# Half of the native fp32 tiles of a gated convolution's C and U products as split pieces

## What was changed

Tiles 0 and 2 of the four native tiles of a stage become narrow split tiles, in stages 1 to 7 (14 of the 32 tiles). Their weights go through the same split buffers as the wide pieces, in two halves. TensorE multiplies the high weights with both halves of x at once (144 columns, a high and a low part of 72), into two places of the PSUM bank, and the low weights with the high half of x (72 columns). `x1_split` now holds the halo columns too, low halos and low own columns ahead of the high ones. VectorE adds the second place to the first (`add_rest`), for which U is now copied out of PSUM by ScalarE (`u_copy`), as C was. A tile's slot is free for the next load once VectorE has made its low half, not once TensorE has multiplied it.

```diff
+NARROW = (0, 2)
+HALOS = Q - OWN
...
+def is_narrow(stage, i):
+
+    return stage > 0 and i in NARROW
+
+
+def split_order():
+
+    order = []
+    for w in range(W_END):
+        for piece in range(PIECES):
+            order += [(("wide", w, piece), half) for half in range(2)]
+            stage = w - W_IN1
+            if 0 <= stage < STAGES * (D // WIDE) and is_narrow(stage, piece):
+                order += [(("n", stage, piece), half) for half in range(2)]
+    return order
...
             def wait_used(what):
 
                 kind, g, i = what
-                if kind == "wide":
-                    sp.wait_ge(w_lo, HALVES * g + 2 * i + 2)
+                if (what, 1) in SPLIT_AT:
+                    sp.wait_ge(w_lo, SPLIT_AT[what, 1] + 1)
...
-                nc.scalar.copy(x1_both[:, tiles, 0:OWN], x1g[:, tiles, 0:OWN]).then_inc(x1_hi, 1)
+                nc.scalar.copy(x1_both[:, tiles, Q:2 * Q], x1g[:, tiles, :]).then_inc(x1_hi, 1)
...
+            def u_copy(j):
+                act.wait_ge(n_done, natives_done(STAGES * j + U, GROUP - 1))
+                wait(act, cu_ready, j)
+                nc.scalar.copy(un[:, :, :], native_tiles(U)).then_inc(u_moved, 1)
...
+                    if (("n", w - W_IN1, i // 2), 1) in SPLIT_AT and i % 2 == 1:
+                        for half in range(2):
+                            w_high(SPLIT_AT[("n", w - W_IN1, i // 2), half])
...
                         if i == 3:
                             move_low(STAGES * j + stage, w - 1, BANKS_OWN[stage])
-                            if stage == C:
-                                c_copy(j)
+                            (c_copy, u_copy)[stage](j)
...
+            def add_rest(to, kind, done):
+
+                own, halos = of_narrow(to[:, :, 0:OWN]), of_narrow(to[:, :, OWN:Q])
+                rest_own, rest_halos = narrow_rest(kind)
+                nc.vector.tensor_tensor(own, rest_own, own, ALU.add)
+                nc.vector.tensor_tensor(halos, rest_halos, halos, ALU.add).then_inc(done, 1)
...
             def times_u(j):
 
-                dve.wait_ge(n_done, GROUP * (STAGES * j + U + 1))
+                dve.wait_ge(u_moved, j + 1)
+                add_rest(un, U, un_ready)
+                dve.wait_ge(un_ready, j + 1)
                 dve.wait_ge(c_ready, j + 1)
...
+                    if (("n", w - W_IN1, i // 2), 1) in SPLIT_AT and i % 2 == 1:
+                        for half in range(2):
+                            w_low(SPLIT_AT[("n", w - W_IN1, i // 2), half])
...
+                if is_narrow(stage, i):
+                    for kt in range(KT):
+                        n = SPLIT_AT[("n", stage, i), kt // (KT // 2)]
+                        at = kt % (KT // 2)
+                        if at == 0:
+                            pe.wait_ge(w_lo, n + 1)
+                        wide_high, wide_low = (part[:, n % SPLITS, P * at:P * (at + 1)] for part in (wh, wl))
+                        nc.tensor.matmul(narrow_tile(stage, i), wide_high, x1_both[:, kt, :].rearrange("p (a n) -> p a n", a=2), start=kt == 0, stop=False,
+                                         skip_group_check=True)
+                        last = nc.tensor.matmul(native_tile(stage, i), wide_low, x1_both[:, kt, Q:2 * Q], start=False, stop=kt == KT - 1, skip_group_check=True)
+                        if at == KT // 2 - 1:
+                            last.then_inc(w_used, 1)
+                    return
...
-                    wide_own(w, i, BANKS_OWN[kind], x1_both)
+                    wide_own(w, i, BANKS_OWN[kind], lambda kt: x1_both[:, kt, HALOS:Q + OWN])
```

More of the change, by code:

```diff
@@ L158, with split_of, split_end, natives_done @@
 BEFORE = [[m for m in range(n) if SLOT_OF[m] == SLOT_OF[n]] for n in range(len(LOADS))]
+def is_narrow(stage, i):
[9 more added lines that the diff above has]
+    return order
+SPLIT = split_order()
+SPLIT_AT = {what: n for n, what in enumerate(SPLIT)}
+def split_of(w, i):
+    return SPLIT_AT[("wide", w, i // 2), i % 2]
+def split_end(w):
+    return split_of(w, HALVES - 1) + 1
+def natives_done(stage, i):
+    return sum(not is_narrow(*tile) for tile in [(s, m) for s in range(stage) for m in range(GROUP)] + [(stage, m) for m in range(i + 1)])
 def wait(engine, semaphore, value):
@@ L187, in trunk @@
         with ExitStack() as layer1:
-            x1_both = sb("x1_split", [P, KT, 2 * OWN], F32R, layer1)
-            f = sb("f", [P, GROUP, BLOCKS, BLOCK], F32, layer1)
+            x1_both = sb("x1_split", [P, KT, 2 * Q], F32R, layer1)
             x1g = sb("x1_gained", [P, KT, Q], F32, layer1)
@@ L246, in trunk @@
             cu = sb("cu", [P, GROUP, BLOCKS, SPAN], F32, second)
+            f = sb("f", [P, GROUP, BLOCKS, BLOCK], F32, second)
+            un = sb("u_native", [P, GROUP, Q], F32, second)
         sb("weighed", [P, 3 * ZS + HEADS * Q + D])
@@ L276, in trunk @@
         n_done, c_ready, rs_diag, rs_spread, rs_copied = (sem(n) for n in ("n_done", "c_ready", "rs_diag", "rs_spread", "rs_copied"))
+        c_whole, u_moved, un_ready = sem("c_whole"), sem("u_moved"), sem("un_ready")
         low_moved, low_added, out_ready = sem("low_moved"), sem("low_added"), sem("out_ready")
@@ L301, in wait_landed, with low_part, raw_part, native_tile @@
             engine.wait_ge(landed[SLOT_OF[n]], 16 * (len(BEFORE[n]) + 1))
[L303 to L307, removed]
+        def low_part(engine, n):
+            return engine.tensor_tensor(wl[:, n % SPLITS, :], raw_part(n), wh[:, n % SPLITS, :].bitcast(F32), ALU.subtract)
+        def raw_part(n):
+            what, half = SPLIT[n]
+            return slot(what)[:, PART * half:PART * (half + 1)]
+        def native_tile(stage, i):
+            return ps[:, BANKS_NATIVE[stage % STAGES], Q * (len(NARROW) + i):Q * (len(NARROW) + i + 1)]
+        def native_tiles(kind):
+            return by_head(ps[:, BANKS_NATIVE[kind], Q * len(NARROW):Q * len(NARROW) + GQ])
+        def narrow_tile(stage, i):
+            n = NARROW.index(i)
+            columns = ps[:, BANKS_NATIVE[stage % STAGES], 0:Q * (GROUP + len(NARROW))].rearrange("p (x n) -> p x n", n=Q)
+            return columns[:, n:len(NARROW) + i + 1:len(NARROW) + i - n, :]
+        def narrow_rest(kind):
+            rest = by_head(ps[:, BANKS_NATIVE[kind], 0:Q * len(NARROW)], len(NARROW))
+            return (rest[:, :, HALOS:Q], rest[:, :, 0:HALOS])
+        def of_narrow(a):
+            return a[:, NARROW[0]:NARROW[-1] + 1:NARROW[1] - NARROW[0], :]
         def by_head(a, heads=GROUP):
@@ L342, in wait_used @@
                 else:
-                    sp.wait_ge(n_done, GROUP * g + i + 1)
+                    sp.wait_ge(n_done, natives_done(g, i))
             def source(what):
@@ L395, in w_high @@
             def w_high(n):
[L397 to L400, removed]
+                what, half = SPLIT[n]
+                if half == 0:
+                    wait_landed(act, what)
+                if n == len(SPLIT) - 1:
                     act.wait_ge(end_landed, 16)
                 wait(act, w_used, n - SPLITS + 1)
-                nc.scalar.copy(wh[:, n % SPLITS, :], raw_part(w, i)).then_inc(w_hi, 1)
+                nc.scalar.copy(wh[:, n % SPLITS, :], raw_part(n)).then_inc(w_hi, 1)
             def root(chain, rows, width):
@@ L562, in x1_high @@
                 tiles = slice(GROUP * m, GROUP * (m + 1))
-                nc.scalar.copy(x1_both[:, tiles, 0:OWN], x1g[:, tiles, 0:OWN]).then_inc(x1_hi, 1)
+                nc.scalar.copy(x1_both[:, tiles, Q:2 * Q], x1g[:, tiles, :]).then_inc(x1_hi, 1)
             def move_low(n, w, bank):
-                act.wait_ge(w_used, HALVES * (w + 1) - (END_HALVES if w == W_END - 1 else 0))
+                act.wait_ge(w_used, split_end(w) - (END_HALVES if w == W_END - 1 else 0))
                 act.wait_ge(*((low_added, n) if n > 0 else (x1_summed, D // WIDE)))
@@ L575, in c_copy @@
             def c_copy(j):
-                act.wait_ge(n_done, GROUP * (STAGES * j + C + 1))
+                act.wait_ge(n_done, natives_done(STAGES * j + C, GROUP - 1))
                 wait(act, cu_ready, j)
-                nc.scalar.copy(cs[:, :, :], by_head(ps[:, BANKS_NATIVE[C], 0:GQ])).then_inc(cs_ready, 1)
+                nc.scalar.copy(cs[:, :, :], native_tiles(C)).then_inc(cs_ready, 1)
+            def u_copy(j):
+                act.wait_ge(n_done, natives_done(STAGES * j + U, GROUP - 1))
+                wait(act, cu_ready, j)
+                nc.scalar.copy(un[:, :, :], native_tiles(U)).then_inc(u_moved, 1)
             def f_high(j):
@@ L586, in _ @@
                     if w > W_OUT0 or i >= SPLITS:
-                        w_high(HALVES * w + i)
+                        w_high(split_of(w, i))
+                    if (("n", w - W_IN1, i // 2), 1) in SPLIT_AT and i % 2 == 1:
+                        for half in range(2):
+                            w_high(SPLIT_AT[("n", w - W_IN1, i // 2), half])
                     if W_OUT0 < w <= W_IN1 and i == 3:
@@ L616, in w_low @@
```

(37 more changed lines are left out.)

## The computation

```python
def short_conv_mixer(xn, w_in, conv_w, conv_b, w_out):
    b_gate, c_gate, u, gate = jnp.split(xn @ w_in, 4, axis=-1)
    cu = c_gate * u
    y = lax.conv_general_dilated(cu, conv_w[:, None, :], window_strides=(1,),
                                 padding=[(CONV_WIDTH - 1, 0)],
                                 dimension_numbers=('NWC', 'WIO', 'NWC'),
                                 feature_group_count=SC_WIDTH) + conv_b
    return (b_gate * y * jax.nn.silu(gate)) @ w_out

def reference(...):
    for i in range(DEPTH):
        xn = rmsnorm(x, norm_g[i])
...
        x = x + y.astype(x.dtype)
    return x
```

## The kernel as it stood

| | before |
|---|---|
| time, median of 3 runs | 645.0 us (644.78 to 645.45) |
| time of the profiled execution | 645.1 us |
| its span, slowest of 8 cores | 643.3 us |
| TensorE busy | 622.5 us (97%) |
| VectorE busy | 341.0 us (53%) |
| ScalarE busy | 295.6 us (46%) |
| DMA | 178.65 MB, mean 278 GB/s |
| native tiles of layer 1 (L1189) | 1024 records, 32 a tile |
| splits of layer 1 and what follows (L403, L304) | 1.05 and 1.22 us each |

### Its profile

One profiled execution on the slowest core, in us unless ns is written; L12 is line 12 of the kernel. 1 busy time (PEld: TensorE's weight loads), 2 busy tenths in 40 slices (PEclk: granted clock), 3 DMA queues, 4 the chain that ended last, 5 costly groups with the idle time before them and its releaser, 6 DMA issues.

```text
span 643.3 us, 10144 instructions; the slowest of 8 cores (642.1 to 643.3 us)
## 1 busy us (share of the span) xinstructions
PE 622.5 (97%) x4370; PEld 552.4 (86%) x4370; DVE 341.0 (53%) x447; ACT 295.6 (46%) x354; POOL 1.2 (0%) x9
## 2 busy tenths in 40 slices
PE   6999999999999999999999999999999999999787
PEld 5656999999999999998999965679999999999553
DVE  3788433356454252222322289973565564753997
ACT  4665325545439152222212267862534343344584
POOL 0000000000000000000000000000000000000000
PEclk8899999999999999999999999999999999999899
DMA  8999999459419833788549899999999999999990
GB/s 245 331 338 334 326 314 323 189 171 303 181 53 318 286 133 134 257 263 261 198 151 320 282 304 344 340 344 338 338 330 347 342 338 345 326 340 336 343 324 17
DMA packets 30735, 178.65 MB, mean 278 GB/s; under 512 B 3228, under 2 KB 7452, under 8 KB 10268
## 3 DMA queue, kind: packets, MB, share of 16 engines
q1 hardware_dynamic: 30320, 177.29, 82.7%
q10 hardware_dynamic: 372, 0.73, 0.5%
HBM read 177.48 MB, written 0.52 MB: 277 GB/s over the span
## 4 chain that ended last, share of the span: by engine, by line
PE 86%; DVE 9%; ACT 2%; DMA 1%; issue 1%; ACTq 0%; SPq 0%; DVEq 0%
PE ps L978 18%; PE ps L1189 18%; PE ps L1084 10%; PE ps L1146 9%; PE ps L1003 9%; PE ps L1065 8%; PE ps L1165 8%; DVE w_low L304 6%; PE ps L1112 2%; DMA ring<-w_wide 1%; PE ps L1100 1%; PE ps L1010 1%; PE ps L1015 0%; ACT w_high L403 0%; PE ps L1017 0%
## 5 line engine op out<-in xcount | busy, mean ns | idle before, releaser
L304 DVE TENSOR_TENSOR w_low<-ring,w_high 128x1024 fp32r<-128x1024 f32 x102 | 121.3, 1221 | 84.5 <-ACT w_high L403 84.3
L403 ACT CAST w_high<-ring 128x1024 fp32r<-128x1024 f32 x102 | 104.0, 1046 | 93.1 <-PE ps L978 50.0
L304 DVE TENSOR_TENSOR w_low<-late_ring,w_high 128x1024 fp32r<-128x1024 f32 x60 | 71.3, 1218 | 45.9 <-ACT w_high L403 45.8
L403 ACT CAST w_high<-late_ring 128x1024 fp32r<-128x1024 f32 x60 | 61.2, 1047 | 50.2 <-PE ps L1003 32.9
L1084 PE MATMUL ps<-qp,x_halves 128*128 128x288 f32 (+2 forms) x528 | 78.3, 297 | 0.0
L1165 PEld LDWEIGHTS ps<-u,ring 128*128 128x128 f32 x512 | 68.6, 191 | 3.0
L1084 PEld LDWEIGHTS ps<-qp,x_halves 128*128 128x128 f32 x528 | 69.1, 190 | 0.1
L1165 PE MATMUL ps<-u,ring 128*128 128x72 f32 x512 | 66.9, 266 | 0.0
L674 DVE SCALAR_TENSOR_TENSOR qp<-ps,prm,qp 128x360 fp32r<-128x360 f32 (+1 forms) x48 | 29.6, 618 | 63.8 <-ACT qp L430 63.7
L1146 PE MATMUL ps<-a,x_split 128*128 128x180 f32 (+5 forms) x432 | 63.3, 303 | 0.0
L1065 PE MATMUL ps<-q_scaled,ring 128*128 128x72 f32 x512 | 62.8, 271 | 0.1
(11 more groups left out here) (139 smaller groups left out, 708.8 us busy)
## 6 DMA issues: line engine op xcount, KB each, us to landing
ring<-w_wide SPq DMA_DIRECT2D x51, 1024.0 KB, 20.2
late_ring<-w_wide SPq DMA_DIRECT2D x29, 1024.0 KB, 22.6
ring<-w_k SPq DMA_DIRECT2D x16, 1024.0 KB, 14.1
ring<-w_v SPq DMA_DIRECT2D x16, 1024.0 KB, 11.1
late_ring<-w_n SPq DMA_DIRECT2D x16, 1024.0 KB, 21.7
ring<-w_n SPq DMA_DIRECT2D x13, 1024.0 KB, 20.5
ring<-w_g SPq DMA_DIRECT2D x8, 1024.0 KB, 7.8
last_a<-w_wide SPq DMA_DIRECT2D x5, 1024.0 KB, 23.8
```

The source lines that it names most:

```text
L304: return engine.tensor_tensor(wl[:, n % SPLITS, :], raw_part(w, i), wh[:, n % SPLITS, :].bitcast(F32), ALU.subtract)
L403: nc.scalar.copy(wh[:, n % SPLITS, :], raw_part(w, i)).then_inc(w_hi, 1)
```

## On the chip

About level: a run takes 0.41% more time than it did.

The time rose from 645.45 to 647.8 us (medians of five executions each): against the kernel before the ratio is 1.0041, 95% interval 1.0026 to 1.0056. The forecast was 637.0 us, 633.5 to 641.5.

What follows compares the result with a forecast made beforehand. TensorE and DMA were taken to bound layer 1's stages, then VectorE's subtractions, the last ending near 628; with some 5.2 us to the end and about a microsecond of friction, span 635.3, plus 1.8: 637.0 us, range 633.5 to 641.5.

Steps and rivals of the forecast that it cites:

- the price of a product: TensorE's narrow tiles: products estimated at 60 and 55 ns, 1.9 us a tile instead of 3.5, giving back 22 us.
- the landing of the loads: Weight loads, 3.1 us a piece, don't get faster: TensorE ends the stage near 581, only 14 of 22 us arrive.
- a landing at 626: End of the kernel: the last loads land near 626 us, plus 2.2 for a split, the same bound as before.
- a microsecond of friction: End of the kernel: about a microsecond added, besides some 5.2 us from the last subtraction to the end.
- VectorE's last stretch: VectorE's closing subtractions: start 14 us earlier, lengthened by about 3.7 us, the last ending near 628.
- The strongest way to the other side: Stages: TensorE waits a microsecond for VectorE at 28 halves and loses its clock; about 650 us, slower given 0.05.

## Review

### Why the prediction was wrong

**Main cause.** The change replaces 14 native fp32 tiles by narrow split tiles, each of 16 products of 144 moving columns and 16 of 72. Such a tile was to take 1.9 us instead of 3.5 and give back 22 us of TensorE. It takes 3.49 us, the same as the native tile taken in the same way, from start to next start, so the change gives TensorE nothing and the kernel can't get faster by it. The price of a product with few moving columns is the loading of its 128 x 128 fp32r stationary operand, about 111 ns, and a narrow tile has as many loads, 32, as the native one. The runs that show it: with 144, 216 or 288 moving columns a step, a step of two loads takes about 222 ns; with one load left out it takes half of that (tile 1.84 us); with both loads cut to 64 columns it takes 125 (tile 1.98 us). The Trainium skill, TensorE: Matmul & The Clock Gate, section LDWEIGHTS (loading the stationary operand), puts a load at its columns divided by 1.2, in ns, from which I estimate 107 for 128 columns and 53 for 64. By that rule, the traces agree within 5% for 128 columns (111 ns); a load of 64 alone was not measured, but two of them fit into the step of 125 ns.

**The step that failed** is the price of a product: "The products of 180 and 216 columns ran seven in 0.50 us, 71 ns each", from which 60 and 55 ns were estimated for the narrow tile's. The 7 counts every record that lies in or reaches into the half microsecond, and these records are 0.26 to 0.35 us long and overlap. The timeline of the kernel before shows the whole block (its first row gives the shape of the first product only; there are 27, of 180 to 432 columns):

```profile
306.78 4.03 PE L1146 MATMUL ps<-a,x_split 128*128 128x216 f32 x27
310.65 0.29 PE L1015 MATMUL ps<-a,x_split 128*128 128x288 f32 x1
```

27 products in 310.65 - 306.78 = 3.87 us are 143 ns each, with 288 columns on average (a column every 0.42 ns at the full clock makes that 120). The nine of 180 and 216 columns among them stand first, and the tenth starts at 307.84: 118 ns each, not 71. The native tile itself, 32 loads and 32 records of 72 columns in 3.5 us, gave 110 ns for each, and that was the row to extrapolate from: it is a load of the same width.

**What held, and how much of it was luck.** The forecast also said that the landing of the loads turns a saving on TensorE into less: 16 output tiles at 3.1 us before 626 put the end of the last stage at about 581 us, so that of 22 us only 14 arrive. With the low products left out, and the tile really at 1.84 us, that stage ended at 579.5 to 585.5 us on the eight cores. ScalarE waited for loads on all of them, and on seven the chain that ended last goes through a load. 23 us of TensorE were worth 7.1 us. That kernel took 637.6 us, where 637.0 had been worked out for 1.9, but so close an agreement is in part luck. On its slowest core the stage ended 4.5 us later than the 581, and the way from there to the end was 4.0 us shorter than forecast, 50.3 us instead of 54.3. What set this last stretch there was VectorE's row of subtractions, whose last ended at 630.5 and not near 628, and not a landing at 626. The forecast's sum doesn't close either: 626 and 2.2 for a split, 5.2 to the end and a microsecond of friction make a span of 634.4 and not 635.3 us, so a time of 636.2 and not 637.0.

**What was mis-sized.** VectorE's last stretch was to be lengthened by 3.7 us, through additions and a copy of U on ScalarE queued behind a split. After the change the copy isn't queued: it starts 0.02 us after the last native tile, and the way from that tile to the product of C and U grew by 0.8 us, from 594.89 - 594.87 on the slowest core before to 596.91 - 596.05 on the slowest after (0.4 for the copy, the rest two additions and their handovers). With stage 7 native again the way from that tile to the end of the span is back at its old length, 48.5 to 49.1 us. With the faster tile the copy does queue: with the low products left out it began 0.0 to 3.2 us after the last native tile (1.0 on the slowest core), and from that tile to the end it was 49.3 to 52.9 us, where it was 48.4 to 49.1 before.

**Where the loss comes from.** Told on core 7, whose span went from 642.4 to 646.0 us: its last native tile ends 2.7 us later, 596.05 against 593.31, and from there to the end it takes 0.9 us more, 49.95 against 49.09. Of the 2.7, 0.5 were already there at 440 us, ahead of the first narrow tile, where the eight cores of the two traces differ by anything from -1.0 to 1.0 us. Another 1.6 are one fall to the lower clock level, which befell two of eight cores and cost each of them 1.6. The last 0.6 to 0.7 grow over the stages on every core. Of these 0.26 come at one place, on all eight cores: near 458 us the second half of a wide piece waits for VectorE's subtraction of that half. The rest is spread over the stages: two wide pieces with their two tiles take 10.88 us instead of 10.85. No run took this part of the loss apart. The 0.9 are the copy and the additions, and went when stage 7 was made native again. With stage 7 alone undone the loss shrinks from 0.41% to 0.15%. The strongest way to the other side had TensorE waiting a microsecond at each of 28 halves and its clock falling through the stages: of waits the 0.26 us at 458 are all that was found, and TensorE counts as busy without a gap over 430 to 580 us, so that did not come; but a falling clock came on two cores, without such waits.

### What to carry to other kernels

Before products are split to save passes, count the loads of the stationary operand: with few moving columns a product costs the load (111 ns for 128 columns here), so that only fewer or narrower loads shorten the work, and more moving columns on the same load (here up to 144) come free. Take the price of a product from the distance between the starts of a long run of equal ones, or from a stretch much longer than one record, and never from a count in a stretch as short as two records. Where one engine eats a backlog that another fills, work out when the backlog is empty before a saving is booked in full. When a later run comes out at the number forecast, compare its parts too: here one was 4.5 us too early and the next 4.0 us too long.

### What the runs showed of the hardware

In a step of two products with 128 columns loaded for each, going from 72 to 144 moving columns in one of them or in both cost nothing: about 222 ns a step for 144, 216 and 288 columns. With 64 columns loaded, a step of 216 moving columns took 125 ns. TensorE busy without a gap did not keep its clock up here: in the kernel with 144 columns a step the granted clock was 0.91 to 0.98 in nearly every 25 us stretch from 455 to 580 us, on all eight cores, and the span 8.9 us longer than after the change (654.9 against 646.0), though TensorE was busy for 25.00 of 25.00 us in these stretches. In the kernel with 288 columns a step it stayed at 1.00 up to 580 us.
